# Five engines' instruction orders planned anew, with another model of transfer landings

### What does this kernel compute?

```python
def prompt_layer(x, p, norm_in, w_in, conv_w, rel_bias, norm_conv, norm_att, w_out,
                 ple_norm, w_ple_gate, w_ple_proj):
    xn = rmsnorm(x, norm_in)
    h, bg, cg, zc, q, k, v, za = project_in(xn, w_in)      # 1024 -> 8 x 512
    u = cg * h
    yc = bg * short_conv(u_ext, conv_w, S) * jax.nn.silu(zc)   # 3 causal taps
...
    # each chunk of 64 queries sees its own chunk and the 8 before it
    ya = band_attention(qc, k_band, v_band, rel, valid, rel_bias).reshape(B, S, D_ATT)
    ya = ya * jax.nn.silu(za)
...
    x = x + merge_out(yc, ya, norm_conv, norm_att, w_out)  # rms of each half, then 1024 -> 1024
    x = per_layer_embed(x, p, ple_norm, w_ple_gate, w_ple_proj)
    return x, k_state, v_state, conv_state

def per_layer_embed(x, p, ple_norm, w_ple_gate, w_ple_proj):
    gate = jax.nn.sigmoid(rmsnorm(x, ple_norm) @ w_ple_gate)
    return x + gate * (p @ w_ple_proj)
```

### Which lines change?

No instruction is added, removed or resized. All due numbers change, as do the look-ahead and the earliness allowed to each engine, so the fixed orders of all five engines are generated again. In the planner's model, a transfer on a ring now lands at least 0.2 us after the one before it on that ring; the shares of the final norm weight, the bias table, the kept keys and values and the caches are larger; the first four input tiles and their probability transposes take longer; and more kinds of transfers, when behind a transpose, make it land later. Only the core of the diff is shown: of `EDGE` none, of `ONCE` and `STEADY` a few numbers.

```diff
-PERIOD = 25.63
+PERIOD = 25.96
 
-LOOK = {"PE": 0.0, "ACT": 0.0, "DVE": 0.0, "POOL": 0.23, "SP": 0.6}
-EARLY = {"PE": 58.11, "ACT": 35.04, "DVE": 60.0, "POOL": 41.17, "SP": 41.03}
+LOOK = {"PE": 0.0, "ACT": 0.09, "DVE": 0.0, "POOL": 0.45, "SP": 0.49}
+EARLY = {"PE": 60.0, "ACT": 51.0, "DVE": 59.97, "POOL": 41.34, "SP": 53.91}
 
-STEADY = {"x": -137.64, "sqx": 33.7, "rx": -19.58, "scx": -43.26, "Tx": 49.79, "Pk": 20.98, "k": 54.12,
+STEADY = {"x": -186.17, "sqx": 55.81, "rx": -151.43, "scx": 34.36, "Tx": 15.01, "Pk": 1.47, "k": 55.14,
...
-ONCE = {("L", 0, 0): 38.88, ("L", 1, 0): 44.97, ("L", 2, 0): 29.19, ("L", 3, 0): 52.15, ("rel", 0, 0): -110.0,
+ONCE = {("L", 0, 0): -97.1, ("L", 1, 0): -11.04, ("L", 2, 0): 33.85, ("L", 3, 0): -22.05, ("rel", 0, 0): -84.97,
...
-("ck", 0, 0): 194.22, ("ck", 1, 0): 301.32, ("ck", 2, 0): 333.23, ("ck", 3, 0): 360.55, ("cv", 0, 0): 339.71,
+("ck", 0, 0): 189.37, ("ck", 1, 0): 276.25, ("ck", 2, 0): 381.22, ("ck", 3, 0): 389.44, ("cv", 0, 0): 353.92,
...
-TRANSFER = {"L": 3.2, "gain": 1.6, "rel": 1.2, "x": 1.6, "Tx": 1.3, "TQ": 1.6, "Ty": 0.6, "Tm": 1.3, "ystore": 1.6, "ko": 0.8, "vo": 0.8, "co": 0.3, "pT": 0.5, "ck": 0.9, "cv": 0.9}
+TRANSFER = {"L": 3.2, "gain": 3.2, "rel": 1.6, "x": 1.6, "Tx": 1.3, "TQ": 1.6, "Ty": 0.6, "Tm": 1.3, "ystore": 1.6, "ko": 1.1, "vo": 1.1, "co": 0.3, "pT": 0.5, "ck": 1.2, "cv": 1.2}
 BEFORE = {"Tx": 0.95, "TQ": 0.95, "Ty": 0.95, "Tm": 0.95}
 AFTER = {"x": 2.0, "L": 3.6, "Tx": 0.87, "TQ": 0.85, "Ty": 0.87, "Tm": 1.3, "ystore": 1.1, "pT": 3.0}
 LATER = 1.2
+HEAVY = "x", "L", "ystore", "pT", "ck", "cv", "ko", "vo"
...
 def transfer(u):
 
     t = TRANSFER[u[0]]
-    return t * (u[1] + 1) / 5 if u[0] == "TQ" and u[1] < GROUP else t
+    if u[0] == "x" and u[1] < 4:
+        return 2.1
+    return 0.7 + 0.9 * (u[1] + 1) / 5 if u[0] == "TQ" and u[1] < GROUP else t
...
-    rings, coming, left, clock, last = {"SP": [], "ACT": [], "POOL": []}, [], {}, 0.0, None
+    rings, coming, left, clock, last = {"SP": [], "ACT": [], "POOL": []}, [], {}, 0.0, {"SP": 0.0, "ACT": 0.0, "POOL": 0.0}
...
                 u = r.pop(0)
-                behind = [x[0] for x in rings.values() if x and x[0][0] in ("x", "L", "ystore")] or [c for c in coming if c[0] < t + 0.5 and c[1][0] in ("x", "L", "ystore")]
-                landed(u, t + AFTER.get(u[0], 1.2) + (LATER if behind and u[0] in ("TQ", "Tx", "Tm", "Ty") else 0.0))
+                behind = [x[0] for x in rings.values() if x and x[0][0] in HEAVY] or [c for c in coming if c[0] < t + 0.8 and c[1][0] in HEAVY]
+                last[engine[u]] = max(t + AFTER.get(u[0], 1.2) + (LATER if behind and u[0] in ("TQ", "Tx", "Tm", "Ty") else 0.0), last[engine[u]] + 0.2)
+                landed(u, last[engine[u]])
```

More of the change, by code:

```diff
@@ L45, in wait_ge @@
             self.e.wait_ge(sem, n)
-PERIOD = 25.63
-LOOK = {"PE": 0.0, "ACT": 0.0, "DVE": 0.0, "POOL": 0.23, "SP": 0.6}
-EARLY = {"PE": 58.11, "ACT": 35.04, "DVE": 60.0, "POOL": 41.17, "SP": 41.03}
-STEADY = {"x": -137.64, "sqx": 33.7, "rx": -19.58, "scx": -43.26, "Tx": 49.79, "Pk": 20.98, "k": 54.12, "Pq": 20.47, "q": -54.68, "Ph": 29.38, "h": -104.51, "Pc": 36.12, "Pv": 43.6, "u": 32.46, "taps": 12.28, "hist": -80.65, "S": -152.64, "Pa": -181.29, "Pb": -150.91, "a": -63.73, "v": -112.49, "sa": -0.62, "m": -6.41, "Pz": -40.81, "m1": 106.17, "e": 73.0, "e1": -26.24, "z": -25.32, "TQ": -40.44, "b": 19.14, "S1": -123.05, "sz": -33.85, "m2": 57.97, "sqc": 57.59, "m3": 34.82, "e2": 3.79, "V": 54.7, "pT": 96.74, "e3": 32.2, "TQ1": 95.55, "S2": 54.22, "m4": 10.14, "m5": 100.8, "e4": 54.62, "e5": -70.61, "V1": -10.16, "TQ2": -116.42, "S3": -63.45, "st": 61.7, "m6": 114.74, "m7": -149.86, "e6": -6.52, "rd": 37.7, "e7": -132.87, "V2": 74.36, "TQ3": -14.7, "V3": -87.66, "y": 120.48, "sqa": -227.47, "rr": 19.58, "ys": -57.03, "Ty": -24.49, "wo": 85.44, "wo1": 0.83, "m11": -71.31, "sqm": 92.15, "rm": -85.46, "scm": 84.01, "Tm": 8.56, "g": 97.72, "p": -48.27, "g1": 105.56, "t": 85.39, "gm": 88.06, "p1": -19.36, "gx": 106.18, "t1": 29.07, "gm1": -198.7, "gx1": -48.36, "sqf": 95.08, "rf": -84.98, "fin": -104.28, "ystore": 120.53}
@@ new lines @@
+PERIOD = 25.96
+LOOK = {"PE": 0.0, "ACT": 0.09, "DVE": 0.0, "POOL": 0.45, "SP": 0.49}
+EARLY = {"PE": 60.0, "ACT": 51.0, "DVE": 59.97, "POOL": 41.34, "SP": 53.91}
+STEADY = {"x": -186.17, "sqx": 55.81, "rx": -151.43, "scx": 34.36, "Tx": 15.01, "Pk": 1.47, "k": 55.14, "Pq": -1.32, "q": -60.61, "Ph": 15.24, "h": 59.06, "Pc": 22.06, "Pv": 23.57, "u": -136.47, "taps": -196.67, "hist": -62.17, "S": -112.66, "Pa": -376.42, "Pb": -185.24, "a": 68.59, "v": -76.08, "sa": -70.37, "m": -94.62, "Pz": -105.36, "m1": 13.14, "e": -146.06, "e1": -267.28, "z": -81.05, "TQ": -218.73, "b": -5.44, "S1": -46.07, "sz": 108.55, "m2": 73.87, "sqc": 31.27, "m3": -262.19, "e2": -120.17, "V": 42.22, "pT": 23.38, "e3": 3.83, "TQ1": 66.21, "S2": -117.34, "m4": 24.71, "m5": 2.48, "e4": 73.87, "e5": -81.36, "V1": 38.22, "TQ2": 70.74, "S3": -99.13, "st": 47.54, "m6": -54.55, "m7": -154.75, "e6": 13.38, "rd": 4.94, "e7": -73.96, "V2": 50.36, "TQ3": 54.52, "V3": -88.72, "y": 84.35, "sqa": -140.13, "rr": -236.01, "ys": -91.53, "Ty": -128.27, "wo": 71.91, "wo1": -36.55, "m11": -55.91, "sqm": -17.8, "rm": 127.69, "scm": 99.85, "Tm": -191.72, "g": -62.89, "p": 27.48, "g1": 83.76, "t": 32.81, "gm": -137.34, "p1": -437.67, "gx": -76.53, "t1": -217.21, "gm1": -302.64, "gx1": 39.3, "sqf": 38.87, "rf": -164.97, "fin": 26.3, "ystore": 171.79}
@@ L58 @@
 EDGE = {
[13 rows of a table removed]
[13 rows of a table added]
 }
-ONCE = {("L", 0, 0): 38.88, ("L", 1, 0): 44.97, ("L", 2, 0): 29.19, ("L", 3, 0): 52.15, ("rel", 0, 0): -110.0, ("L", 4, 0): 59.08, ("L", 5, 0): 65.94, ("W", 0, 0): 69.16, ("W", 2, 0): 14.6, ("W", 1, 0): 21.36, ("X", 0, 0): -14.35, ("W", 3, 0): -52.76, ("xT", 0, 0): -3.4, ("L", 6, 0): -46.26, ("W", 5, 0): -11.97, ("W", 4, 0): -60.08, ("W", 6, 0): 68.77, ("W", 7, 0): -5.07, ("L", 7, 0): -10.93, ("X", 1, 0): 39.01, ("W", 8, 0): -30.8, ("xT", 1, 0): -9.77, ("W", 9, 0): -5.35, ("X", 2, 0): -41.04, ("W", 10, 0): 35.63, ("xT", 2, 0): -71.06, ("W", 11, 0): 29.88, ("L", 8, 0): -96.49, ("W", 12, 0): 94.81, ("W", 14, 0): -15.58, ("W", 13, 0): -84.37, ("tab", 0, 0): 15.74, ("X", 3, 0): -32.67, ("W", 15, 0): 18.93, ("L", 9, 0): 23.29, ("xT", 3, 0): -26.83, ("W", 17, 0): 33.64, ("W", 19, 0): 7.83, ("mask", 0, 0): 29.85, ("W", 16, 0): 57.68, ("W", 18, 0): -1.31, ("L", 10, 0): -48.14, ("W", 20, 0): -49.07, ("W", 21, 0): -52.95, ("W", 22, 0): 99.27, ("W", 23, 0): 25.17, ("W", 24, 0): 54.15, ("L", 11, 0): 47.91, ("W", 26, 0): 75.75, ("W", 25, 0): 80.52, ("W", 27, 0): -58.21, ("L", 12, 0): 57.7, ("W", 29, 0): 26.66, ("W", 28, 0): 44.26, ("W", 31, 0): -51.94, ("W", 30, 0): 30.51, ("L", 13, 0): 12.12, ("W", 33, 0): -46.94, ("W", 32, 0): 38.85, ("W", 34, 0): 111.11, ("W", 35, 0): 81.35, ("L", 14, 0): 36.9, ("W", 37, 0): -68.09, ("W", 36, 0): 78.53, ("W", 39, 0): 75.16, ("W", 38, 0): 26.81, ("L", 15, 0): 64.87, ("W", 41, 0): -34.46, ("W", 40, 0): -17.23, ("W", 42, 0): -4.97, ("W", 43, 0): 5.31, ("L", 16, 0): 20.54, ("W", 45, 0): 19.68, ("W", 47, 0): 15.09, ("W", 44, 0): 106.37, ("W", 46, 0): 42.73, ("L", 17, 0): 23.6, ("W", 49, 0): 40.8, ("W", 51, 0): -10.13, ("W", 53, 0): 49.42, ("W", 55, 0): 36.76, ("gain", 0, 0): 65.37, ("W", 48, 0): 6.5, ("W", 50, 0): -13.82, ("W", 52, 0): 90.78, ("W", 54, 0): 122.4, ("W", 57, 0): 69.69, ("W", 56, 0): 75.35, ("W", 58, 0): 69.49, ("W", 59, 0): 46.77, ("L", 18, 0): -1.34, ("W", 61, 0): 78.92, ("W", 60, 0): 130.69, ("W", 63, 0): 70.96, ("W", 62, 0): 75.57, ("L", 19, 0): 82.28, ("W", 64, 0): 35.13, ("W", 65, 0): 110.07, ("L", 20, 0): 101.8, ("W", 66, 0): 43.46, ("gf", 0, 0): 22.83, ("W", 68, 0): 16.57, ("W", 70, 0): 48.86, ("W", 72, 0): 79.4, ("W", 67, 0): 52.88, ("W", 69, 0): 89.81, ("L", 21, 0): -10.95, ("W", 71, 0): 39.25, ("W", 73, 0): 83.46, ("L", 22, 0): 125.21, ("W", 74, 0): 108.27, ("W", 75, 0): 38.09, ("L", 23, 0): 71.87, ("W", 77, 0): 77.46, ("W", 76, 0): 141.78, ("W", 78, 0): 83.03, ("L", 24, 0): 72.98, ("W", 79, 0): 142.71, ("W", 80, 0): 79.25, ("W", 81, 0): 146.61, ("ck", 0, 0): 194.22, ("ck", 1, 0): 301.32, ("ck", 2, 0): 333.23, ("ck", 3, 0): 360.55, ("cv", 0, 0): 339.71, ("cv", 1, 0): 526.81, ("cv", 2, 0): 343.71, ("cv", 3, 0): 392.56, ("ck", 0, 1): 476.01, ("ck", 1, 1): 581.21, ("ck", 2, 1): 574.44, ("ck", 3, 1): 528.53, ("cv", 0, 1): 581.72, ("cv", 1, 1): 534.72, ("cv", 2, 1): 583.35, ("cv", 3, 1): 581.83, ("sm", 0, 0): 909.52, ("ck", 0, 2): 845.86, ("ck", 1, 2): 802.63, ("ck", 2, 2): 877.64, ("ck", 3, 2): 867.73, ("ck", 0, 3): 853.83, ("ck", 1, 3): 768.46, ("ck", 2, 3): 897.57, ("ck", 3, 3): 888.21, ("cv", 0, 2): 725.15, ("cv", 1, 2): 825.6, ("cv", 2, 2): 892.05, ("cv", 3, 2): 872.58, ("cv", 0, 3): 916.98, ("cv", 1, 3): 914.1, ("cv", 2, 3): 829.11, ("cv", 3, 3): 885.87}
@@ new lines @@
```

(1 more changed line is left out.)

### What did one profiled run look like?

How to read it: one execution, slowest core, us unless ns; L and a number is a source line. 1 busy time by engine, 2 the same in 40 slices (tenths; PEclk the granted TensorE clock), 3 DMA queues, 4 the chain that set the end, 5 groups by cost and what they waited for, 6 DMA issues and landing times.

```text
span 947.2 us, 33893 instructions; the slowest of 8 cores (937.2 to 947.2 us)
## 1 busy us (share of the span) xinstructions
PE 876.2 (92%) x12992; PEld 622.0 (66%) x12992; DVE 647.8 (68%) x1263; ACT 588.5 (62%) x1175; POOL 243.5 (26%) x435
## 2 busy tenths in 40 slices
PE   2878999999999999999999999999999999998974
PEld 1766756676676677777776677777777766675631
DVE  3477677667677677777777767777777767677732
ACT  3665667566676666666666676666666666665532
POOL 2100123222332322222223332222222222221523
PEclk7799999999999999999999999999999999999987
DMA  9999767667688866777677686665566795757962
GB/s 271 308 325 263 185 106 128 121 119 127 105 139 105 139 121 130 122 127 119 132 133 133 126 149 106 124 128 115 118 133 127 120 158 131 144 77 145 134 96 78
DMA packets 271151, 134.22 MB, mean 142 GB/s; under 512 B 249360, under 2 KB 257808, under 8 KB 267792
## 3 DMA queue, kind: packets, MB, share of 16 engines
q1 hardware_dynamic: 261632, 125.69, 65.0%
q0 software_dynamic: 9360, 6.36, 6.3%
HBM read 57.22 MB, written 19.94 MB: 81 GB/s over the span
## 4 chain that ended last, share of the span: by engine, by line
PE 72%; DMA 13%; DVE 5%; issue 3%; ACT 3%; POOL 1%; SPq 1%; DVEq 0%; ACTq 0%; POOLq 0%
PE bk L597 28%; PE bk L693 10%; PE bk L592 10%; DMA PT<-Pe 6%; PE bk L680 6%; PE bk L683 6%; PE scores L632 4%; PE pv L660 3%; PE bk L703 2%; DMA late<-late 2%; PE scores L640 2%; DMA VC<-wa 2%; DMA xr<-xa 1%; ACT Pe L818 1%; DVE nm L990 1%
## 5 line engine op out<-in xcount | busy, mean ns | idle before, releaser
L597 PE MATMUL bk<-xsT,Win 128*128 128x128 bf16 x6336 | 382.7, 220 | 8.9 <-DVE Win L894 5.5
L597 PEld LDWEIGHTS bk<-xsT,Win 128*128 128x128 bf16 x6336 | 361.7, 98 | 20.3 <-issue 10.5
L818 ACT ACTIVATE Pe<-scores,nm 128x640 bf16<-128x640 f32 (+4 forms) x264 | 199.0, 757 | 126.8 <-DVE nm L990 116.7
L990 DVE TENSOR_REDUCE nm<-scores 128x1 f32<-128x640 f32 (+4 forms) x264 | 196.5, 775 | 37.1 <-PE scores L640 35.6
L693 PE MATMUL bk<-Wg,late 128*128 128x512 bf16 x528 | 127.2, 384 | 6.5 <-DMA late<-late 5.9
L592 PE MATMUL bk<-Win,xsT 128*128 128x512 bf16 x528 | 125.3, 383 | 0.4 <-DVE u L947 0.2
L1133 POOL TENSOR_TENSOR xr<-xr,gt 128x512 f32<-128x512 f32 x66 | 83.8, 1270 | 82.1 <-DVE gt L1034 80.7
L1099 POOL TENSOR_TENSOR st<-st,cst 128x1 f32<-128x1 f32 x99 | 21.2, 214 | 270.9 <-ACT late L824 125.5
L1034 DVE SCALAR_TENSOR_TENSOR gt<-gt,bk 128x512 f32<-128x512 f32 x66 | 44.9, 682 | 65.2 <-ACT gt L835 63.4
L693 PEld LDWEIGHTS bk<-Wg,late 128*128 128x128 bf16 x528 | 49.6, 99 | 60.6 <-issue 11.9
L1022 DVE SCALAR_TENSOR_TENSOR xr<-bk,st,xr 128x512 f32<-128x512 f32 x66 | 49.4, 748 | 52.2 <-PE bk L683 52.2
(11 more groups left out here) (122 smaller groups left out, 1080.0 us busy)
## 6 DMA issues: line engine op xcount, KB each, us to landing
xr<-xa SPq DMA_DIRECT2D x33, 512.0 KB, 4.4
ya<-xr SPq DMA_DIRECT2D x33, 512.0 KB, 3.2
Wg<-wa SPq DMA_DIRECT2D x8, 1024.0 KB, 17.4
Wout<-wa SPq DMA_DIRECT2D x6, 1024.0 KB, 15.4
KC<-wa SPq DMA_DIRECT2D x6, 1024.0 KB, 14.0
VC<-wa SPq DMA_DIRECT2D x5, 1024.0 KB, 14.3
pT<-pa POOLq DMA_DIRECT2D x33, 64.0 KB, 3.7
PT<-Pe SPq DMA_TRANSPOSE x132, 3.8
```

The lines of the kernel that those rows point to most:

```text
L597: i = T_.matmul(bank[:, 128 * j:128 * j + 128], lhsT=Win[:, d, f:f + 128], rhs=X[:, d, :], start=(d == 0), stop=(d == 7), skip_group_check ...
L818: S_.activation(out=Pe[:, j % 2, lo // 128:5, e, :], in_=scores_ps[:, e, lo:640].rearrange("p (b k) -> p b k", k=128), func=AF.Exp, bias=n ...
L990: V_.tensor_reduce(out=nm[:, n % 2, h:h + 1], in_=scores_ps[:, e, keys_from(n):640], axis=mybir.AxisListType.X, op=ALU.max, negate=True).t ...
```

### How fast was the old version?

| | |
|---|---|
| time, median of 3 runs | 946.44 us (943.44 to 947.56) |
| profiled execution | 948.32 us |
| its span (slowest core; the 8 cores 937.2 to 947.2) | 947.2 us |
| PE (TensorE matmul) busy | 876.2 us (92%) |
| DVE (VectorE) / ACT (ScalarE) / POOL (GpSimd) busy | 647.8 / 588.5 / 243.5 us |
| chain that ended last | PE 72%, DMA 13%, DVE 5%, ACT 3%, issue 3% |
| moved by DMA | 134.22 MB, mean 142 GB/s |

### Did it help?

About level: a run takes 0.42% more time than it did.

The changed kernel took 952.08 us (median of 20 executions; before 947.74 us, median of 20). The ratio is 1.0042, with an interval of 1.0026 to 1.0059: slower by 0.42%, about 4 us. The ratio leaves out executions in which the cores of one die ran at a clearly lower granted clock, so it isn't quite the quotient of the two medians. The profiled execution took 950.23 us, and its slowest core (core 5) 949.2 us. In the two profiled executions the 8 cores took 946.4 us after and 942.5 us before on average, so the whole set moved, not one core.

What follows compares the result with a forecast made beforehand. The prediction took TensorE to bound the kernel and summed 946.4 - 3 (start) - 3 (end) + 2 (new waits) = 942.4 us. It forecast 942.5 us, with a range of 932 to 954 us.

Steps and rivals of the forecast that it cites:

- TensorE bounds the kernel and the middle can only lose: From 400 to 600 us TensorE is busy 200.00 of 200 us, so a new order can gain nothing there.
- 3 us come back at the start: Start, behind the weight load: about 3 of 9.0 us return from waits for VectorE casts and probability transposes.
- 3 us come back at the end, as the transposes are issued earlier: From 860 to 920 us, earlier transposes (sample tile's probabilities, ahead of the gate) return 3 of 10.5 us.
- 2 us for new waits: A charge of 2 us for new waits that a fresh order opens in the middle or at the ends.
- The other side: one transpose per tile 0.25 us late, 8 us in all: Middle: one transpose per tile 0.25 us late, 32 tiles cost 8 us, about 954 us; chance 0.24 of over 0.5% slower.

### Why was the prediction wrong?

The forecast was 942.5 us (its terms add up to 942.4), 4 us faster than the 946.4 us known then, in the range of 932 to 954 us. The time came to 952.08 us, inside the range, but on the other side: 0.42% slower (0.26% to 0.59%).

**The main cause.** The new order leaves TensorE without work behind a chain of evictions (ScalarE and VectorE reading results out of PSUM) while the first tiles fill the pipeline. From 120 to 160 us, 7.8 us are lost after and 1.7 us before (idle time whole, busy time at half the clock as half, mean over cores); from 160 to 200 us the new order makes good 2.9 us, which leaves 3.2 us of the 3.9 us by which the mean core was slower in the profiled executions. Of the 6.1 us in the first stretch about 4 are idle time (5.7 against 1.7 us), the rest is the clock: on one core TensorE waited 1.98, 0.88 and 1.28 us within 6 us, for the reader of a PSUM bank, for an exponential and for another bank's reader. The granted clock fell to half during the second of these waits, and the 8 matmuls of 512 columns behind the third took 3.57 us instead of 1.89. All four kernels with the new order there lost 7.6 to 8.1 us in that stretch, and all four with the old order 1.5 to 1.7. Over both stretches together it is 8.5 to 10.1 us against 5.7 to 7.0.

How much of the measured time this is has been tested by halves. With the new order only up to 700 us the kernel was 0.29% slower than before (0.06% to 0.52%), 2.9 us in the mean span of the cores. With the new order only from 700 us on it was 0.16% slower (-0.09% to 0.40%), 1.9 us in the mean span. So about three fifths lie in the first half and two fifths in the end. The end's share rests on the times: the traces put it at 0.0 us, with a standard error of 1.4. For the stall at 120 us the closest pair is a kernel with the old order for the first 60 us alone and one with it for the first 200 us: the first still has the stall and takes 2.8 ± 0.7 us more in the mean span. But that the stall is the whole of the first half is read from the traces, not shown by the times. The kernel with the old order for the first 200 us lost the stall and still took 952.3 us (ratio 1.0031): it lost 1.3 us more than before where the two orders meet and, after 860 us, 2.2 us more than the changed kernel at half the clock, with the same idle time there. It ends 2.1 ± 0.6 us later in the mean than the one with the old order up to 700 us; whether the new order from 200 to 700 us costs this or the joint does stays open, as does which engine's order makes the stall, since all five were always exchanged together.

**"TensorE bounds the kernel and the middle can only lose": right.** It was busy for 199.75 of the 200 us from 400 to 600, and for all 200 before.

**"3 us come back at the start": the step that failed.** The forecast took 3 us off two waits of TensorE before 130 us, 9.0 us in all. They did move, on the slowest cores: 5.5 us for weight casts of VectorE became 3.2 us for casts of ScalarE, and 3.5 us for transposes of the probabilities became 5.1 us. But a wait is not a price by itself: up to 120 us the new order lost 0.9 us more, not 3 less. The forecast looked for the start's losses up to 130 us and left out that the pipeline is still filling until 200 us: from 120 to 200 us the new order lost 9.0 us and the old one 5.8.

**"3 us come back at the end, as the transposes are issued earlier": given back, and the reason failed.** The two waits that this term meant, for the transposes of the sample tile's probabilities and for the one ahead of the gate, shrank from 10.5 to 8.9 us, and from 800 to 860 us the lost time fell from 4.9 to 1.8 us. After 860 us it rose from 26.5 to 29.6 us, so nothing was left of the gain. The transposes were not issued earlier: on the slowest cores the last two of the probabilities were issued from 892.97 us on before (span 947.2) and from 902.95 us on after (span 949.2). The new wait of 6.7 us is for the transpose ahead of the last tile's output projection, and that one did not wait for its issue. VectorE wrote its input from 918.69 to 919.24 us, after waiting for GpSimd, and it was issued at 919.37:

```profile
918.69 0.55 DVE L1019 TENSOR_SCALAR yb<-y,st 128x512 bf16<-128x512 f32 x1 [2.47 <-POOL st L1114]
```

TensorE had no independent work left by then; that it had used it up from 800 to 860 us is argued from the two stretches. With the old order put back after 860 us, that wait was gone and others took its place: TensorE was idle for 24.5 us there all the same (24.9 in the changed kernel, 22.2 before), and the mean span stayed 2.5 us above that of the kernel before.

**"2 us for new waits": the right kind, too small a size.** From 120 to 200 us alone they cost 3.2 us net, and the new order's end another 1.9 us by the times.

**"The other side: one transpose per tile 0.25 us late, 8 us in all": did not happen.** From 200 to 800 us 2.7 us are lost after, 3.6 before. The slowdown came from the filling of the pipeline and the end.

**The opening is not the cause, though it looks bad.** The longest wait in the trace is that for the first scaled tile, 9.5 us before and 13.1 us after. ScalarE now takes a weight cast first, which waited until 17.11 us for its gain (the small constants are issued behind a weight chunk); before, it took the first tile at 14.75 us. So TensorE began its first tile at 22.7 instead of 18.9 us. With only the first 60 us in the new order the kernel took 949.85 us beside 950.99 us (ratio 0.9985, 0.9951 to 1.0018): the 3.8 us were absorbed while the weights were loaded, for which the DMA was busy anyway (share 0.99 from 10 to 40 us before and after), and by 80 us TensorE had done as much as in the kernel before (busy for 48.3 and 47.8 us from 10 to 80 us on one core). With only the first 60 us in the old order the kernel was slower than the changed one, 957.64 us (ratio 1.0064).

### What carries over to other kernels?

A wait at one end is worth only what is still missing at the other side of it: sum what TensorE loses, idle time and half clock together, by stretch up to where the pipeline is full, and compare those sums, not the longest waits. An order that is better for the last tiles can stand longer before the last dependent chain, where what it gained is given back. Two plans can be joined at a given time to find which stretch of an order costs, but the joint can have a price of its own (here 1.3 us more were lost from 160 to 200 us with a joint at 200, about the size of the spread), so join them where both are steady and make the mirror image too.

### What did the runs show of the hardware?

Waits of 1 to 2 us close together came with half the clock. On one core of the changed kernel TensorE waited 1.98 us, worked for 0.24 us and waited again, and the granted clock fell to 0.50 at about 122.9 us, with no wait over 2 us just before it; it was back at 1.00 from 130 us on. Over 120 to 160 us the granted clock was 0.91 on that core, and 1.00 without these waits. From 120 to 130 us it fell on all 8 cores of the changed kernel and on none of the kernel before. The Trainium skill, page "TensorE: Matmul & The Clock Gate", Part 1, says that the throttled state is the default and that activity releases the throttle, with 426.7 ns for a matmul of 512 columns at 1.2 GHz and 215.7 ns at 2.4 GHz. The trace agrees with the two levels: 3.57 us for 8 of them is 446 ns each, 1.89 us is 236 ns each, ends of the pipeline included.

The cores of one execution differ by 10 us with the same instructions, and the slower ones tend to have the lower mean clock, though not each of them. The kernel before, spans and clocks by core:

```profile
core 1: 947.0 us, clock 0.968
...
core 3: 937.2 us, clock 0.977
...
core 7: 947.2 us, clock 0.974
```

Over 34 executions of the kernel before, a mean clock lower by 0.01 goes with a span about 8 us longer (correlation -0.73). Which of the two brings the other isn't shown.

The metric takes the slowest of eight, so a difference of 2 us in an order hides in it, while the mean over the cores shows it.
